# First units of a hybrid decoder layer in another order of loads, casts and projections

### What does this kernel compute?

```python
def reference(x, ln_g, w_in, ..., w_out, final_g):
    h = x                                              # (8, 4096, 1024) float32
    xn = rms_norm(h, ln_g)                             # over the 1024 numbers of a row
    proj = einsum('bsd,de->bse', xn, w_in)             # 1024 -> 6 * 1024 columns
    b_gate, c_gate, x_conv, g_conv, x_lru, g_lru = split(proj)
    y_conv = b_gate * causal_conv_w3(c_gate * x_conv)
    y_conv = headwise_rms_norm(y_conv, 8) * silu(g_conv)
    u = causal_conv_w4(x_lru) + conv_b
    r = sigmoid(blockdiag(u, w_a) + b_a); i = sigmoid(blockdiag(u, w_i) + b_i)
    log_a = 8 * r * log_sigmoid(lam)
    state = scan(exp(log_a), sqrt(-expm1(2 * log_a)) * (i * u))   # along the sequence
    y_lru = headwise_rms_norm(state, 16) * silu(g_lru)
    h = h + einsum('bse,ed->bsd', concat(y_conv, y_lru), w_out)
    return rms_norm(h, final_g)
```

### What does the change do?

- DMA by SyncE: the row ln_g comes first, then all eight first tiles of x with no wait between them; tiles 8 and 9 follow once the GC weights of unit 0 are there. The gain final_g is loaded in iteration 2 of the unit loop.
- ln_g is spread over 128 partitions by two matmuls of a row of ones, and copied from PSUM by ACT; before, a DMA wrote 128 copies.
- DMA by GpSimd: the weights of unit 0 kind by kind between the power steps of the tiles; the cast for unit u + 2 and the pieces of w_out are issued later in an iteration than before, by unit u instead of u + 1.
- The gate weights come in one transfer, and DVE copies them into the two diagonal blocks; before, four transfers wrote the blocks.
- The squares, powers and normalisations of the eight tiles run without unit 0's work between them; DVE's work on the parameters follows after them.
- The order of the projections of unit 0 changes (ORDER0), and the transposes of tiles 4 to 7 come after the first of them instead of after the third.

```diff
@@ -27,8 +27,8 @@
 ORDER = (("X", 0), ("X", 1), ("XC", 0), ("GL", 0), ("GL", 1), ("GC", 0),
          ("CC", 0), ("XC", 1), ("CC", 1), ("GC", 1), ("BB", 0), ("BB", 1))
 
-ORDER0 = (("X", 0), ("XC", 0), ("GL", 0), ("X", 1), ("GL", 1), ("GC", 0),
-          ("CC", 0), ("XC", 1), ("CC", 1), ("GC", 1), ("BB", 0), ("BB", 1))
+ORDER0 = (("X", 0), ("XC", 0), ("X", 1), ("XC", 1), ("GL", 0), ("GL", 1),
+          ("GC", 0), ("CC", 0), ("CC", 1), ("GC", 1), ("BB", 0), ("BB", 1))
 
 P_CW, P_LW, P_LB, P_BA, P_BI, P_LAM, P_CG, P_LG = 0, 3, 7, 8, 9, 10, 11, 12
 P_C, P_C2, P_BAH, P_BIH = 13, 14, 15, 16
@@ -68,7 +67,7 @@
     xr = [sb("xr%d" % i, [128, D], F32) for i in range(2)]
     xn = [sb("xn%d" % i, [128, D], BF16) for i in range(2)]
     junk = sb("junk", [128, D], BF16)
-    st_i = [sb("sti%d" % i, [128, 4], F32) for i in range(2)]
+    st_i = [sb("sti%d" % i, [128, 4], F32) for i in range(8)]
     st_o = [sb("sto%d" % i, [128, 4], F32) for i in range(2)]
     mhalf = sb("mhalf", [128, 1], F32)
     xnT = [sb("xnT%d" % i, [128, NK, TS], BF16) for i in range(2)]
@@ -96,23 +95,26 @@
+    g_row, one_row = fgb[0:1, :], xr[0][0:1, 0:128]
+    gw_in = xr[1][:, 0:512].bitcast(BF16).rearrange("p (g e) -> p g e", e=64)
...
@@ -207,6 +209,10 @@
         s = g % 2
         if g >= 2:
             h.wait_ge(d_o[s], 16 * (g // 2))
+        elif g == 0:
+            h.wait_ge(e_g, 2)
+        else:
+            h.wait_ge(v_gw, 2)
         h.dma_start(out=xr[s][:], in_=x_d[g * 128:(g + 1) * 128, :]).then_inc(d_r[s], 16)
 
     def store_out(h, g):
@@ -217,15 +223,17 @@
         h.dma_start(out=out_d[g * 128:(g + 1) * 128, :], in_=xr[s][:]).then_inc(d_o[s], 16)
 
     def sp_program(h):
-        for g in range(4):
+        h.dma_start(out=g_row, in_=lng_d).then_inc(d_lng, 16)
+        for g in range(8):
             load_x(h, g)
-        h.wait_ge(d_wk[0][KINDS.index("GL")], 16)
-        for g in range(4, 8):
-            load_x(h, g)
+        h.wait_ge(d_wk[0][KINDS.index("GC")], 16)
         load_x(h, 8)
         load_x(h, 9)
         for u in range(NU + 9):
             load_x(h, u + 10)
+            if u == 2:
+                h.wait_ge(e_g, 2)
+                h.dma_start(out=fgb[:], in_=bass.AP(fg_d.tensor, 0, [[0, 128], [1, D]])).then_inc(d_fg, 16)
             store_out(h, u - 9)
             load_r(h, u - 7)
         for s in range(2):
@@ -249,7 +257,7 @@
         h.dma_start(out=wout[:, 2 * q:2 * q + 2, :], in_=src[:, 2 * q:2 * q + 2, :]).then_inc(d_wo[q], 16)
 
     def pow_in(h, g):
-        s = g % 2
+        s = g % 8
         h.wait_ge(v_IS, g + 1)
         h.tensor_tensor(out=st_i[s][:, 2:3], in0=st_i[s][:, 1:2], in1=mhalf[:], op=ALU.pow).then_inc(p_PI, 1)
 
@@ -293,7 +301,7 @@
 
     def pool_program(h):
         cast_kind(h, 0, 0)
-        cast_kind(h, 0, 1)
+        h.memset(one_row, 1.0).then_inc(p_one, 1)
         h.memset(mhalf[:], -0.5).then_inc(p_ini, 1)
         h.memset(epsb[:], EPS).then_inc(p_ini, 1)
         h.memset(oneb[:], 1.0).then_inc(p_ini, 1)
@@ -303,36 +311,21 @@
         h.memset(HS[:], 0.0).then_inc(p_ini, 1)
         h.memset(gw[:], 0.0).then_inc(p_gw, 1)
         h.wait_ge(p_ini, NINI)
-        pow_in(h, 0)
-        for k in (2, 3):
-            cast_kind(h, 0, k)
-        pow_in(h, 1)
-        h.wait_ge(p_gw, 1)
-        for gi, wd in enumerate((wa_d, wi_d)):
-            src = wd.rearrange("(c two) d e -> two d c e", two=2)
-            for two in range(2):
-                h.dma_start(out=gw[two * 64:(two + 1) * 64, gi, :, two * 64:(two + 1) * 64],
-                            in_=src[two]).then_inc(d_gw, 16)
-        pow_in(h, 2)
-        for k in (4, 5):
-            cast_kind(h, 0, k)
-        pow_in(h, 3)
         halo_x(h, 0)
         halo_a(h, 0)
-        for g in range(4, 8):
+        for g in range(8):
             pow_in(h, g)
-            cast_kind(h, 1, g - 4)
-        cast_kind(h, 1, 4)
-        cast_kind(h, 1, 5)
+            if g in (2, 4, 5, 6):
+                cast_kind(h, 0, {2: 1, 4: 2, 5: 3, 6: 4}[g])
+        h.dma_start(out=gw_in, in_=gw_d.rearrange("p (g e) -> p g e", e=64)).then_inc(d_gw, 16)
+        cast_kind(h, 0, 5)
+        for k in range(6):
+            cast_kind(h, 1, k)
         for u in range(NU + 9):
             if 1 <= u < NU:
                 halo_x(h, u)
             if u < NU:
                 save_x(h, u)
-            if u >= 1:
-                cast_w(h, u + 1)
-                if u < 9:
-                    load_wout(h, u - 1)
             if u == 0:
                 pow_in(h, 8)
             if out_of(u) is not None:
@@ -343,6 +336,9 @@
                 if u >= 1:
                     halo_a(h, u)
                 save_a(h, u)
+                cast_w(h, u + 2)
+                if u < 8:
+                    load_wout(h, u)
                 save_h(h, u)
 
 
@@ -353,6 +349,8 @@
             h.wait_ge(*w_ready(u, kind))
         if kind == "X":
             h.wait_ge(v_XT, 8 * m + 4 * i + 4)
+        if u == 0 and q < 2:
+            h.wait_ge(a_g, q + 1)
         if u or q >= 4:
             ub, qb = (u, q - 4) if q >= 4 else (u - 1, q + 8)
             kb, ib = order_of(ub)[qb]
@@ -380,7 +378,7 @@
         kind = "RI"[gi]
         b = aux_free(h, kind, 2 * u + i)
         if u == 0:
-            h.wait_ge(d_gw, 64)
+            h.wait_ge(v_gw, 2)
         h.wait_ge(v_U, 4 * u + 4)
         h.matmul(bank[b], lhsT=gw[:, gi, u % 8, :], rhs=lUH[:, half(i)], start=True, stop=True).then_inc(
             (e_R, e_I)[gi], 1)
@@ -419,17 +417,24 @@
         last.then_inc(e_O, 1)
 
     def pe_program(h):
+        h.wait_ge(p_one, 1)
+        h.wait_ge(d_lng, 16)
+        for i in range(2):
+            h.matmul(bank[i], lhsT=one_row, rhs=g_row[:, half(i)], start=True, stop=True).then_inc(e_g, 1)
         h.wait_ge(d_idb, 16)
         for g in range(4):
             transposes(h, g)
         for u in range(NU + 9):
-            if u < NU:
+            if u == 0:
+                proj(h, u, 0)
+                for g in range(4, 8):
+                    transposes(h, g)
+                proj(h, u, 1)
+                proj(h, u, 2)
+            elif u < NU:
                 proj(h, u, 0)
                 proj(h, u, 1)
                 proj(h, u, 2)
-            if u == 0:
-                for g in range(4, 8):
-                    transposes(h, g)
             if out_of(u) is not None:
                 out_half(h, out_of(u), 0)
             if u == 1:
@@ -448,11 +453,14 @@
                 proj(h, u, 4)
                 proj(h, u, 5)
                 proj(h, u, 6)
+                if u == 0:
+                    proj(h, u, 7)
                 gate(h, u, 0, 0)
                 gate(h, u, 0, 1)
                 gate(h, u, 1, 0)
                 gate(h, u, 1, 1)
-                proj(h, u, 7)
+                if u:
+                    proj(h, u, 7)
                 proj(h, u, 8)
                 proj(h, u, 9)
                 if in_of(u) is not None:
@@ -468,9 +476,9 @@
         if way == "in":
             buf, s, v = xin_of(g)
             h.wait_ge(s, v)
-            if g >= 2:
-                h.wait_ge(v_XN, g - 1)
-            acc = st_i[g % 2]
+            if g >= 8:
+                h.wait_ge(v_XN, g - 7)
+            acc = st_i[g % 8]
         else:
             buf = xr[g % 2][:]
             h.wait_ge(v_O, 2 * g + 2)
@@ -584,10 +592,11 @@
 
     def act_program(h):
         h.dma_start(out=idb[:], in_=idb_d).then_inc(d_idb, 16)
-        bc = lambda t: bass.AP(t.tensor, 0, [[0, 128], [1, D]])
-        h.dma_start(out=lng[:], in_=bc(lng_d)).then_inc(d_lng, 16)
         h.dma_start(out=PAR[:].rearrange("p j c -> p (j c)"), in_=par_d).then_inc(d_par, 16)
-        for g in range(4):
+        for i in range(2):
+            h.wait_ge(e_g, i + 1)
+            h.activation(out=lng[:, half(i)], in_=bank[i], func=AF.Copy).then_inc(a_g, 1)
+        for g in range(8):
             square_row(h, "in", g)
         h.wait_ge(d_par, 16)
         h.wait_ge(p_ini, NINI)
@@ -596,17 +605,15 @@
         h.activation(out=PAR[:, :, P_C], in_=PAR[:, :, P_C], func=AF.Ln, bias=oneb[:]).then_inc(a_par, 1)
         h.dma_start(out=ones[:], in_=ones_d).then_inc(d_nrm, 16)
         h.dma_start(out=blk[:], in_=blk_d).then_inc(d_nrm, 16)
-        h.dma_start(out=fgb[:], in_=bc(fg_d)).then_inc(d_fg, 16)
         h.wait_ge(v_par, 3)
         for u in range(NU + 9):
             if u == 0:
                 copy_x(h, u, 0)
                 tap_x(h, u, 0)
                 copy_xc(h, u, 0)
-                for g in range(4, 8):
-                    square_row(h, "in", g)
                 copy_x(h, u, 1)
                 tap_x(h, u, 1)
+                copy_xc(h, u, 1)
             elif u < NU:
                 copy_x(h, u, 0)
                 copy_x(h, u, 1)
@@ -634,7 +641,8 @@
             silu_l(h, u, 1)
             tanh_i(h, u, 0)
             tanh_i(h, u, 1)
-            copy_xc(h, u, 1)
+            if u:
+                copy_xc(h, u, 1)
             if u == 0:
                 square_row(h, "in", 8)
```

(56 more changed lines are left out.)

### What does the profiler show before the change?

One profiled execution on the slowest core, in us unless ns is written; L12 is line 12 of the kernel. 1 busy time (PEld: TensorE's weight loads), 2 busy tenths in 40 slices (PEclk: granted clock), 3 DMA queues, 4 the chain that ended last, 5 costly groups with the idle time before them and its releaser, 6 DMA issues.

```text
span 1016.1 us, 16255 instructions; the slowest of 8 cores (1014.2 to 1016.1 us)
## 1 busy us (share of the span) xinstructions
PE 969.2 (95%) x4608; PEld 441.8 (43%) x4608; DVE 771.1 (76%) x803; ACT 756.5 (74%) x1027; POOL 145.7 (14%) x290
## 2 busy tenths in 40 slices
PE   1689999999999999999999999999999999999797
PEld 1234444444444444444444444444444444444343
DVE  3379999998787888778788777787877787777533
ACT  2379999999777887777788777778777877877311
POOL 4211111112111111111111111111000000000000
PEclk9799999999999999999999999999999999999899
DMA  9905666666544355455335444533444443340143
GB/s 182 208 21 105 120 116 117 118 115 133 129 111 103 93 117 108 100 108 122 95 96 122 104 104 104 118 75 78 105 83 84 104 103 77 80 96 28 57 153 137
DMA packets 24085, 107.38 MB, mean 106 GB/s; under 512 B 4928, under 2 KB 5056, under 8 KB 20160
## 3 DMA queue, kind: packets, MB, share of 16 engines
q0 software_dynamic: 9312, 54.79, 32.3%
q1 hardware_dynamic: 13824, 50.34, 14.9%
q10 hardware_dynamic: 864, 1.22, 0.5%
HBM read 144.35 MB, written 16.78 MB: 159 GB/s over the span
## 4 chain that ended last, share of the span: by engine, by line
PE 92%; DMA 3%; DVE 2%; ACT 1%; issue 1%; SPq 0%; POOL 0%; DVEq 0%; ACTq 0%; POOLq 0%
PE ps L367 63%; PE ps L418 22%; PE ps L385 3%; DMA Y<-x 2%; PE ps L396 1%; PE ps L391 1%; PE ps L403 1%; DMA wbuf<-w_in_r 1%; ACT junk L480 0%; DVE l L659 0%; SPq L202 0%; DVE cB L688 0%; POOL sti L254 0%; DVE xr L792 0%; DVE xnT L776 0%
## 5 line engine op out<-in xcount | busy, mean ns | idle before, releaser
L367 PE MATMUL ps<-xnT,wbuf 128*128 128x512 bf16 x3072 | 686.1, 380 | 3.0 <-DVE xnT L776 1.9
L367 PEld LDWEIGHTS ps<-xnT,wbuf 128*128 128x128 bf16 x3072 | 298.5, 98 | 362.2 <-issue 12.7
L418 PE MATMUL ps<-wout,Y 128*128 128x512 bf16 x1024 | 231.8, 382 | 4.8 <-DVE Y L720 4.8
L418 PEld LDWEIGHTS ps<-wout,Y 128*128 128x128 bf16 x1024 | 100.8, 99 | 127.8 <-issue 9.0
L659 DVE SCALAR_TENSOR_TENSOR l<-l,PAR,l 128x1024 f32<-128x1024 f32 x96 | 123.0, 1281 | 11.6 <-ACT l L497 5.2
L784 DVE TENSOR_TENSOR xr<-ps,xr 128x512 f32<-128x512 f32 x64 | 44.2, 690 | 109.0 <-PE ps L418 109.0
L578 ACT ACTIVATE l<-ps,epsb 128x512 f32<-128x512 f32 x64 | 40.5, 683 | 72.3 <-PE ps L396 72.3
L688 DVE SCALAR_TENSOR_TENSOR cB<-cA,PAR,cB 128x1024 f32<-128x1024 f32 x64 | 82.1, 1283 | 12.7 <-POOL cA L281 9.2
L259 POOL TENSOR_TENSOR sto<-sto,mhalf 128x1 f32<-128x1 f32 x32 | 33.0, 1030 | 357.3 <-DVE sto L757 357.3
L739 DVE TENSOR_TENSOR_SCAN l<-l,HS 128x1024 f32<-128x1024 f32 x32 | 75.2, 2351 | 7.2 <-DVE l L731 7.2
L480 ACT ACTIVATE junk<-xr 128x1024 bf16<-128x1024 f32 x32 | 33.6, 1050 | 51.8 <-DVE xr L784 51.8
(11 more groups left out here) (65 smaller groups left out, 1088.0 us busy)
## 6 DMA issues: line engine op xcount, KB each, us to landing
wbuf<-w_in_r POOLq DMA_DIRECT2D x30, 1536.0 KB, 12.8
xr<-x SPq DMA_DIRECT2D x32, 512.0 KB, 3.6
out<-xr SPq DMA_DIRECT2D x32, 512.0 KB, 2.7
xin<-x SPq DMA_DIRECT2D x24, 512.0 KB, 3.8
Y<-x SPq DMA_DIRECT2D x8, 512.0 KB, 12.6
wout<-w_out_r POOLq DMA_DIRECT2D x8, 512.0 KB, 17.4
wbuf<-w_in_r POOLq DMA_DIRECT2D x12, 256.0 KB, 9.9
lng<-ln_g ACTq DMA_DIRECT2D x1, 512.0 KB, 10.6
```

Of the source, the lines that this page charges most:

```text
L367: last = h.matmul(b, lhsT=wbuf[s][:, kk, k, :], rhs=xnT[m % 2][:, k, half(i)], start=(k == 0), stop=(k == NK - 1))
L418: last = h.matmul(bank[b], lhsT=y_block(m, t, c), rhs=wout[:, c, half(i)], start=(c == 0), stop=(c == 15))
```

### How fast was the old version?

| | us |
|---|---|
| median of 3 runs | 1020.46 (1017.69 to 1020.9) |
| the profiled execution's own time | 1017.18 |
| its span, slowest core | 1016.1 |
| PE busy | 969.2 (95%) |
| DVE busy | 771.1 (76%) |
| ACT busy | 756.5 (74%) |
| GpSimd (POOL) busy | 145.7 (14%) |

### Faster or slower?

Faster: a run takes 1.0% less time than it did.

The changed kernel takes 1009.38 us (median of four runs), the kernel before 1020.6 us beside it. The ratio of the undisturbed runs is 0.9897, 95% interval 0.9877 to 0.9917: 1.0% faster, about 11 us.

What follows compares the result with a forecast made beforehand. PE was taken to bound the kernel from 64.5 us on, after waiting 29.5 us for normalised tiles. Continuous PE near 51 to 53 us plus 1.7 us was summed to a 12 to 14 us gain: 1007.5 us, range 1002 to 1014.

Steps and rivals of the forecast that it cites:

- the stated 12 to 14 us: Prologue: summed gain from PE turning continuous near 51 to 53 us, plus 1.7 us for fewer matmuls left.
- the cause of the late second X projection: Prologue: PE's 29.5 us wait for normalised tiles comes mainly from the second four x tiles issued behind the weights.
- The pace of the tiles: Prologue on DVE: rows there by about 20 us, about 2.2 us a tile, normalisations from near 10 to near 28 us.
- The gate weights' wait: Unit 0: DVE waits for gate weights before finishing parameters, delaying ACT; last tap near 39 us, cast near 44 us.
- The bonus for the new projection order: Unit 0 on PE: 8 matmuls left instead of 16 when PE becomes continuous, worth 1.7 us.
- That the gain stays to the end: After the prologue: PE sets the pace as before, so the whole 12 to 14 us should reach the end.
- the rival that all would be lost there: First units: DVE and ACT fall behind, late weights add waits, about 1022 us; chances 0.07 within 0.3%, 0.02 slower.

### Why was the prediction right, and where it was not?

The forecast was 1007.5 us, between 1002 and 1014; measured were 1009.4 us, against 1020.6 us before. The direction, the size and the place of the gain were right, a prologue in which the tiles of x are ready earlier. Its own terms do not quite add up to the stated 12 to 14 us: 64.5 us less 51 to 53 us, and 1.7 us more, are 13.2 to 15.2 us. By the medians the gain was 11.2 us.

**Main cause.** The eighth tile of x is normalised and transposed 12.7 us earlier (30.5 instead of 43.2 us, mean of the cores), and PE keeps 9.6 us of it to the end. It takes two things together: the rows of all eight tiles issued ahead of the weights, and on ACT, DVE and PE their work unbroken instead of behind unit 0's first projections. Both alone in the kernel before gave 9.0 us (1012.46 against 1021.42 us). The row order without the engines' order gave about 3 us (1016.76 us, ratio 0.9972), and the changed kernel with its last four rows held back kept only about 2 us (1017.45 us, ratio 0.9981). With the two orders alone the eighth tile came 8.1 of the 12.7 us earlier. The other 4.6 us were not taken apart: with ln_g again by a 512 KB broadcast the changed kernel took 1014.54 us, and its eighth tile came 3.2 us later; that computing the statistics a tile ahead saves 0.89 us of idle a tile is read from the timeline; the order of the weights and the single transfer of the gate weights were not run alone.

**The step that failed: the cause of the late second X projection.** It was put down "mainly" to the second four tiles of x being issued behind the weights, since the chain held a wait of 15.95 us for them. That figure is the flight of the eighth tile's transfer, from its issue to its landing, and not what it cost; ACT, in the kernel before, stood idle for the last two rows for only 3.58 and 1.12 us:

```profile
30.57 1.05 ACT L480 ACTIVATE junk<-Y 128x1024 bf16<-128x1024 f32 x1
...
36.66 1.06 ACT L480 ACTIVATE junk<-Y 128x1024 bf16<-128x1024 f32 x1 [3.58 <-DMA Y<-x]
...
38.94 1.06 ACT L480 ACTIVATE junk<-Y 128x1024 bf16<-128x1024 f32 x1 [1.12 <-DMA Y<-x]
```

With the rows issued first and nothing else changed those waits were gone, and yet on the slowest core the second X projection began at 45.9 us, against 45.2: the fifth square stands in ACT's program behind the copies of the first two projections, and ran at 32.4 us (30.6 before); behind it each tile went through statistic, power step and normalisation in turn, the last three 2.84 us apart. The forecast held because it had summed the whole change, in which the late rows and the program order are both gone.

**The pace of the tiles was sized well.** Rows by about 20 us, the first normalisation near 10, the eighth ending near 28: measured 21.1 us for the last square's start, 11.9 and 28.9 us. The first was not held by ln_g but by the second tile of x: DVE's program computes the statistic of tile 1 ahead of it, and ACT's square of tile 1 waited for its row until 10.47 us. (The terms of that sum, 28 us, 1.0 us and twice 3.5 us, give 36.0 us for the end of the second X projection, where 35.5 was written.)

**The gate weights' wait was seen, but its term was too small.** The prediction put the last tap near 39 us and the cast near 44, and let PE go on with other projections meanwhile. On the core that became the slowest, the cast ended at 45.5 us, and PE ran out of free PSUM banks: 4.2 us of waiting, and then a lower clock. The gate matmuls, which followed the cast after 0.14 us in the kernel before, began at 48.37 us, 2.9 us behind it, because PE still had to finish the projections ahead of them. Windows of that core (start:end, length, busy PE, weight loads, DVE, ACT, GpSimd with numbers of instructions, granted clock, DMA share, GB/s):

```profile
29.40:34.80 5.40, 5.39 (x28) 2.30 (x25) 0.75 (x2) 0.00 (x0) 1.86 (x4) 1.00 1.00 240
34.80:39.00 4.20, 0.01 (x1) 0.04 (x2) 1.19 (x4) 1.42 (x3) 0.00 (x0) 0.79 1.07 168
39.00:42.00 3.00, 3.00 (x8) 1.04 (x9) 1.28 (x1) 1.98 (x4) 0.19 (x1) 0.50 1.09 163
42.00:45.00 3.00, 3.00 (x11) 1.14 (x10) 2.74 (x3) 1.88 (x2) 0.00 (x0) 0.66 0.85 138
45.00:48.40 3.40, 3.40 (x18) 1.50 (x17) 0.52 (x1) 0.60 (x1) 0.00 (x0) 1.00 0.06 10
```

At full clock 24 matmuls took 5.34 us. PE then stood still for 4.2 us, the granted clock fell to 0.50 of full speed (1.2 of 2.4 GHz) and came back at about 44 us; the 32 matmuls from 39 us on took 9.54 us, where at the pace of those 24 they would have taken 7.1. So the wait cost its 4.2 us and 2.4 us of slow matmuls. The Trainium skill, page "TensorE: Matmul & The Clock Gate", Part 1, says that the array's clock is gated to 1.2 GHz after idling and returns after sustained work; the trace agrees, with 0.50 after the 4.2 us of idle and 1.00 from 45 us on.

On the mean of the cores 2.8 of the 12.7 us were lost between the eighth and the ninth tile's transposes. With the two copies of the gate weights moved behind unit 0's taps PE's wait for ACT was gone on every core, the mean span fell by 2.0 us, and the kernel took 1006.35 us; the interval of that ratio (0.9848 to 0.9930) is too wide to prove the step by times.

**The bonus for the new projection order did not exist.** 1.7 us were counted for 8 matmuls of unit 0 left instead of 16 when PE turns continuous. In both programs two projections, 16 matmuls, follow the transposes of the ninth tile, from which on PE is nearly without a gap; the one projection less stands ahead of them, behind the gates. With the old order put back the changed kernel took 1008.85 us, the same. One projection more ahead of the gates delays them (46.4 against 45.5 us), and the ninth tile's transposes come at the same time within 0.2 us in either order. What sets that time is not shown by a run of its own; in the timelines they wait for ACT's and DVE's work on the ninth tile, which stands behind the last tap in their programs.

**That the gain stays to the end was right.** From the ninth tile's transposes to the end both kernels take the same, 952.5 and 952.8 us. DVE and ACT, busy for 36.6 and 37.7 of the 40 us from 70 us on, gave back only a few tenths; the rival that all would be lost there did not come about.

### What carries over to other kernels?

A prologue is a chain over several in-order programs: moving a transfer forward pays only when the instruction that takes it moves forward too, and a long DMA piece in the chain is the transfer's flight, not the time lost to it, and can hide the program order just behind it. Look, for each wait that goes away, at what stands next before that instruction on its engine. And put waits for data that is needed late (here the gate weights) behind the work that others wait for early (here the parameters): an in-order engine passes a late transfer on to everybody.

### What did the runs show of the hardware that was not expected?

- The core whose tiles were ready first became the slowest. Core 6 had the eighth tile's transposes at 29.0 us and PE at full clock; it ran dry and waited 4.2 us. Core 0 had them at 29.6 us, but its clock was at 0.50 in 30.4 to 34.8 us, so it was busy with the same projections until ACT was ready, had full clock (0.98, then 1.00) from there on, and ended 4.8 us earlier (1003.5 against 1008.3 us). Up to 1.1 us of that can be due to its gate weights, which came earlier (ACT's first copy at 36.47 against 37.58 us). Core 1 does not have this advantage: its first copy ran at 37.41 us and its eighth tile's transposes only at 30.77 us; it too had the clock at 0.50, did not wait, began the gates at 46.18 against 48.37 us, and ended at 1005.1 us. A faster PE that then runs dry can end behind a slower one that does not. These are cores of one execution compared, not an experiment, and why the clock of cores 0 and 1 was low at 30 us and that of core 6 was not is open. Core 0, then core 1:

```profile
30.40:34.80 4.40, 4.40 (x14) 1.60 (x12) 0.69 (x1) 0.00 (x0) 1.47 (x3) 0.50 1.01 203
34.80:39.00 4.20, 4.20 (x21) 1.79 (x20) 1.19 (x4) 2.54 (x5) 0.10 (x1) 0.98 1.07 171
...
30.00:35.00 5.00, 4.23 (x17) 2.06 (x18) 1.91 (x3) 0.00 (x0) 3.01 (x6) 0.50 1.05 223
39.00:42.00 3.00, 3.00 (x16) 1.37 (x14) 1.40 (x2) 2.57 (x5) 0.19 (x1) 1.00 1.12 165
```

- A 512 KB broadcast of one row on ACT's queue delayed the small transfer issued behind it more than anything else: the parameters (72 KB) landed after 14.0 us instead of 5.7 (11.6 to 14.0 instead of 5.0 to 6.4 us over the eight cores; in the kernel before, which has the broadcast too, 14.0 us). The tiles of x on SyncE's queue landed after 15.3 instead of 11.5 us (median), the first of them after 6.2 instead of 5.6 us. The Trainium skill, page "DMA: Bandwidth & Descriptors", section "Queues, rings and completion order", says that each DMA engine takes turns between the queues and serves each in order; the trace agrees in that the transfer behind the broadcast in its own queue paid most. The order within a queue is not all: the identity matrix (32 KB), issued ahead of the broadcast on the same queue, landed after 6.4 instead of 1.8 us.
